# A gapless ring for expert weights, x parked in DRAM, and 32-slot matmuls ahead of 64-slot ones

### Which function is being tuned?

```python
h = rms_norm(x, ffn_pre_g[l])
if l % 2 == 0:
    f = swiglu(h, w_gate_d[i], w_up_d[i], w_down_d[i])            # D_FF = 2816
else:
    f = moe_swiglu(h, w_router[i], w_gate_e[i], w_up_e[i], w_down_e[i])
x = x + rms_norm(f, ffn_post_g[l])

def swiglu(h, w_gate, w_up, w_down):
    return (jax.nn.silu(h @ w_gate) * (h @ w_up)) @ w_down

# moe_swiglu: combine = softmax gates of the top 2 of 8 experts, zero elsewhere
for e in range(N_EXPERTS):                                         # D_FF_EXPERT = 3584
    out = out + combine[..., e:e + 1] * swiglu(h, w_gate[e], w_up[e], w_down[e])
```

### What was edited?

The sizes and places of the buffers change. The ring of the expert weights becomes one stretch of 43,520 words, in which pieces lie one behind another without gaps and the next round starts at word 0 when a piece would not fit (the first round has 45,568 words). It now covers the place of x and of the last norm's gains: x is written to the output tensor in DRAM after the attention of layer 1, and read back with the gains when the last piece over its place has been used. The first gate piece is loaded ahead of the weights of attention 1. The first sums are copied into the accumulator, where before it was zeroed and added to. The passes of 96-slot experts run the 32-slot matmuls of all 8 pieces first and the 64-slot ones behind them; down sums do so as well. The scratch memory of the software DMA queue goes from 16384 to 2048 bytes.

```diff
-RAW = 0
-HI = RAW + RING * SLOT
-LO = HI + RING * SLOT
-X = LO + RING * SLOT
-H = X + TT * D
+SCRATCH = 2048
+EARLY = (16384 - SCRATCH) // 4
+RAW_A = EARLY
+HI_A = RAW_A + 2 * SLOT
+LO_A = HI_A + 2 * SLOT
+RAW_B = LO_A + 5 * SLOT
+HI_B = RAW_B + 3 * SLOT
+RAW_C = HI_B + 3 * SLOT
+HI_C = RAW_C + SLOT
+LO_C = HI_C + SLOT
+RAW_AT = (RAW_A, RAW_A + SLOT, RAW_B, RAW_B + SLOT, RAW_B + 2 * SLOT, RAW_C)
+HI_AT = (HI_A, HI_A + SLOT, HI_B, HI_B + SLOT, HI_B + 2 * SLOT, HI_C)
+LO_AT = (*(LO_A + i * SLOT for i in range(RING - 1)), LO_C)
+X = LO_C + SLOT
+GPOST = X + TT * D
+FACC = GPOST + D
+H = FACC + TT * D
 GPRE = H + TT * D
-GPOST = GPRE + D
...
-RING_E = (0, 1, 6, 7, 12, 13, 14, 15, 2, 3, 8, 9, 16, 17, 4, 5, 10, 11)
-NRING = len(RING_E)
-assert NRING % 2 == 0 and all(b == a + 1 for a, b in zip(RING_E[0::2], RING_E[1::2]))
...
+EARLY_K, LATER_K = range(EARLY // SLOT), range(EARLY // SLOT, KD)
+RING_WORDS, RING_ONCE, RING_AGAIN = FACC, H, X
+LOAD_SEMS = 32
...
+    def place(loads, size, size_once):
+
+        at_word, sem_of, behind, count, live = {}, {}, {}, [0] * LOAD_SEMS, []
+        word, end, seen, last_on = 0, size_once, -1, [-1] * LOAD_SEMS
+        for i, (q, n, words) in enumerate(loads):
+            if word + words > end:
+                word, end = 0, size
+            over = [p for p in live if p[1] < word + words and word < p[2]]
+            behind[q] = max((p[0] for p in over), default=None)
+            seen = max([seen] + [p[0] for p in over])
+            live = [p for p in live if p not in over]
+            s = i % LOAD_SEMS
+            assert last_on[s] <= seen
+            count[s] += 1
+            for j in range(n):
+                at_word[q + j], sem_of[q + j] = word + j * (words // n), (s, count[s])
+                live.append((q + j, word + j * (words // n), word + (j + 1) * (words // n)))
+            last_on[s] = q + n - 1
+            word += words
+        return at_word, sem_of, behind, count
+
+    AT_WORD, LOADED, BEHIND, LOADS = place([load for x in range(EXPERTS) for load in loads_of(x)], RING_WORDS, RING_ONCE)
+    AT_WORD_AGAIN, LOADED_AGAIN, BEHIND_AGAIN, AGAIN = place(loads_of("again"), RING_AGAIN, RING_AGAIN)
+    LAST_OVER_X = max(q for q, word in AT_WORD.items() if word + SLOT > X and q > 3 * KD)
...
+            def after_attention(first, words):
+
+                def over(a, n):
+                    return first < a + n and a < first + words
+
+                if over(RAW_A, 2 * SLOT):
                     sp.wait_ge(piece_used, base + 8)
-                elif q == 2:
+                if over(HI_A, 2 * SLOT):
                     wait_full(sp, 1, "poolout")
-                elif q == 4:
+                if over(LO_A, 2 * SLOT):
                     wait_full(sp, 1, f"pT{HEADS - 1}")
-                elif q == 6:
+                if over(LO_A + 2 * SLOT, 3 * SLOT):
                     wait_full(sp, 1, f"a{HEADS - 1}")
                     sp.wait_ge(piece_used, base + 9)
-                elif q == 9:
+                if over(RAW_B + SLOT, SLOT) or over(HI_B, SLOT):
                     sp.wait_ge(piece_used, base + 10)
-                elif q == 11:
+                if over(RAW_B + 2 * SLOT, SLOT) or over(HI_B + SLOT, SLOT):
                     sp.wait_ge(piece_used, base + 11)
-                elif q == 13:
+                if over(HI_B + 2 * SLOT, 4 * SLOT):
                     wait_full(sp, 1, "o11")
-
-            def load_rows(x, e, kind, c):
+                if over(X, TT * D + D):
+                    sp.wait_ge(x_parked, 16 * TT)
+                    sp.wait_ge(chosen_ready, 1)
+
+            def ring_free(x, q, words):
+
+                if not isinstance(x, int):
+                    behind = BEHIND_AGAIN[q]
+                    wait_used(sp, x, -1 if behind is None else behind)
+                elif BEHIND[q] is not None:
+                    wait_used(sp, x, BEHIND[q])
+                else:
+                    after_attention(word_of(x, q), words)
...
+            load_rows(0, 0, "gate", 0, EARLY_K)
+            sp.wait_ge(gu_split, 2 * DCH)
+            sp.wait_ge(d_split, DCH)
+            attention_loads(1)
...
-                load_rows(visit, e_now, "gate", 0)
+                load_rows(visit, e_now, "gate", 0, range(KD) if visit else LATER_K)
...
+            wait_used(sp, EXPERTS - 1, LAST_OVER_X)
+            for t in range(TT):
+                sp.dma_start(x[:, t, :], out[0, t * P:(t + 1) * P, :]).then_inc(x_back, 16)
+            sp.dma_start(gpost[:, :], ffn_post_g[1, :].partition_broadcast(P)).then_inc(gpost_last, 16)
...
-                gains(gpost[:, :], ffn_post_g[layer, :], gpost_loaded)
                 if layer == 0:
+                    gains(gpost[:, :], ffn_post_g[0, :], gpost_loaded)
                     pool.wait_ge(h_ready, 2 * 2 * TT)
                     gains(gpre[:, :], attn_pre_g[1, :], gpre_loaded)
                     pool.wait_ge(x_updated, 2 * TT)
                     gains(gpost[:, :], attn_post_g[1, :], gpost_loaded)
                 else:
-
-                    nc.gpsimd.memset(facc[:, :, :], 0.0).then_inc(facc_zeroed, 1)
+                    for t in range(TT):
+                        pool.dma_start(out[0, t * P:(t + 1) * P, :], x[:, t, :]).then_inc(x_parked, 16)
...
-                    V_.tensor_tensor(facc[:, t, n * BK:(n + 1) * BK], facc[:, t, n * BK:(n + 1) * BK],
-                                     B_PAIR[n][:, :], ALU.add).then_inc(added, 1)
+                    total = facc[:, t, n * BK:(n + 1) * BK]
+                    if isinstance(before, int) and before == 0:
+                        V_.tensor_copy(total, B_PAIR[n][:, :]).then_inc(added, 1)
+                    else:
+                        V_.tensor_tensor(total, total, B_PAIR[n][:, :], ALU.add).then_inc(added, 1)
...
-            dve.wait_ge(gpost_loaded, 16 * 4)
+            dve.wait_ge(gpost_last, 16)
+            dve.wait_ge(x_back, 16 * TT)
...
-                return ring[slot_of(x, q)]
-
-            def project(x, kind, c, ks):
+                a = word_of(x, q)
+                return ring[:, a:a + SLOT]
+
+            def project(x, kind, c, ks, part):
 
                 xt = xt_of(x)
                 main, extra = (G_MAIN, G_EXTRA) if kind == "gate" else (U_MAIN, U_EXTRA)
                 w, rows = CHUNKS[c] // 4, CHUNKS[c] // (2 * P)
-                if wide(x):
-                    for k in ks:
+                if part == "extra":
+                    for k in ks if wide(x) else ():
...
-                for k in ks:
+                for k in ks if part == "main" else ():
...
-                for first in range(0, blocks, blocks // 2):
-                    ks = range(first, first + blocks // 2)
+                for ks in (range(blocks),):
...
-                    project(x, "gate", c, FIRST_K)
+                    project(x, "gate", c, range(KD), "extra")
+                    if not wide(x):
+                        project(x, "gate", c, FIRST_K, "main")
                     if before is not None:
                         turn_acts(*before)
-                    project(x, "gate", c, SECOND_K)
+                    project(x, "gate", c, range(KD) if wide(x) else SECOND_K, "main")
                     if before is not None:
                         sum_down(*before)
                     elif not (isinstance(x, int) and x == 0):
                         pe.wait_ge(aT_turned_ready, n)
-                    project(x, "up", c, FIRST_K)
+                    project(x, "up", c, range(KD), "extra")
+                    if not wide(x):
+                        project(x, "up", c, FIRST_K, "main")
                     pe.wait_ge(main_silu, n + 1)
                     if c == 0 and ahead_of:
                         pe.wait_ge(extra_silu, wide_before(x) * ECN + 1)
                         gather(ahead_of)
                     if c and not alone and x in SPREAD_IN:
                         scatter(SPREAD_IN[x], spread_before(x), 1)
-                    project(x, "up", c, SECOND_K[0:2])
+                    project(x, "up", c, range(6) if wide(x) else SECOND_K[0:2], "main")
                     if c == 0 and not alone and x in SPREAD_IN:
                         if ahead_of:
                             pe.wait_ge(xT_front, gather_no(x + 1) + 1)
@@ -2180,7 +2235,7 @@
                         scatter(SPREAD_IN[x], spread_before(x), 0)
                     if c:
                         turn_gates(x)
-                    project(x, "up", c, SECOND_K[2:])
+                    project(x, "up", c, SECOND_K[2:], "main")
...
-    nc = bacc.Bacc("TRN2", target_bir_lowering=False, num_devices=1)
+    nc = bacc.Bacc("TRN2", target_bir_lowering=False, num_devices=1, dynamic_dma_scratch_size=SCRATCH)
```

More of the change, by code:

```diff
@@ L100 @@
 JOBS, USES_BEFORE_UNITS = bank_plan()
-RAW = 0
-HI = RAW + RING * SLOT
-LO = HI + RING * SLOT
-X = LO + RING * SLOT
-H = X + TT * D
+SCRATCH = 2048
[15 more added lines that the diff above has]
+H = FACC + TT * D
 GPRE = H + TT * D
-GPOST = GPRE + D
-ET = GPOST + D
```

(123 more changed lines are left out.)

### Where does the old version spend its time?

One profiled execution on the slowest core, in us unless ns is written; L12 is line 12 of the kernel. 1 busy time (PEld: TensorE's weight loads), 2 busy tenths in 40 slices (PEclk: granted clock), 3 DMA queues, 4 the chain that ended last, 5 costly groups with the idle time before them and its releaser, 6 DMA issues. The chain is left out here.

```text
span 1254.2 us, 17330 instructions
## 1 busy us (share of the span) xinstructions
PE 1199.6 (96%) x7222; PEld 636.4 (51%) x7222; DVE 305.1 (24%) x514; ACT 265.7 (21%) x455; POOL 39.6 (3%) x73
## 2 busy tenths in 40 slices
PE   6999999998999999999999999899999989999996
PEld 6887888886888444334334333234433322433332
DVE  5686544546674200000000100100000010000102
ACT  5465443335462100000010010010000001001001
POOL 2300000001300000000000000000000000000000
PEclk9999999998998999999999999999999999999999
DMA  8528556523657789999999999999999999999994
GB/s 318 186 68 286 196 188 201 201 79 134 206 202 308 269 325 370 414 423 419 423 420 422 417 417 425 419 423 423 418 415 420 422 423 420 425 417 414 423 421 178
DMA packets 86414, 419.46 MB, mean 334 GB/s; under 512 B 6785, under 2 KB 29585, under 8 KB 63809
## 3 DMA queue, kind: packets, MB, share of 16 engines
q1 hardware_dynamic: 84224, 412.05, 82.0%
q0 software_dynamic: 1968, 5.80, 1.4%
q10 hardware_dynamic: 144, 0.52, 0.2%
HBM read 417.30 MB, written 1.05 MB: 334 GB/s over the span
## 5 line engine op out<-in xcount | busy, mean ns | idle before, releaser
L2079 PE MATMUL bank<-ring,xT 128*64 128x384 f32 (+1 forms) x2048 | 400.2, 543 | 0.1
L2079 PEld LDWEIGHTS bank<-ring,xT 128*64 128x64 f32 x2048 | 141.9, 137 | 250.3 <-issue 247.3
L2112 PE MATMUL bank<-ring,aT_main 128*64 128x512 f32 x896 | 198.3, 595 | 4.9 <-DMA ring<-in_w_down_e 4.9
L2112 PEld LDWEIGHTS bank<-ring,aT_main 128*64 128x64 f32 x896 | 62.4, 137 | 131.1 <-issue 121.2
L2072 PE MATMUL bank<-ring,xT 128*32 128x384 f32 (+1 forms) x1024 | 110.8, 559 | 14.4 <-DMA ring<-in_w_gate_e 7.7
L1660 PE MATMUL bank<-hi,eT_hi 128*128 128x512 f32 x176 | 70.4, 400 | 1.7 <-DVE eT_lo L1403 1.7
L2072 PEld LDWEIGHTS bank<-ring,xT 128*32 128x32 f32 x1024 | 28.0, 110 | 84.4 <-issue 55.9
L1664 PE MATMUL bank<-hi,eT_lo 128*128 128x512 f32 x176 | 68.8, 391 | 0.0
L1663 PE MATMUL bank<-lo,eT_hi 128*128 128x512 f32 x176 | 68.7, 390 | 0.0
L1576 DVE TENSOR_TENSOR facc<-facc,bank 128x512 f32<-128x512 f32 x16 | 11.0, 689 | 195.6 <-PE bank L2026 195.6
L1373 DVE TENSOR_TENSOR lo<-raw,hi 128x2048 fp32r<-128x2048 f32 x22 | 50.3, 2292 | 24.8 <-ACT hi L1001 24.8
(11 more groups left out here) (247 smaller groups left out, 1265.4 us busy)
## 6 DMA issues: line engine op xcount, KB each, us to landing
ring<-in_w_down_e SPq DMA_DIRECT2D x40, 2048.0 KB, 26.5
ring<-in_w_gate_e SPq DMA_DIRECT2D x64, 1024.0 KB, 21.7
ring<-in_w_up_e SPq DMA_DIRECT2D x64, 1024.0 KB, 22.9
ring<-in_w_gate_e SPq DMA_DIRECT2D x64, 768.0 KB, 23.7
ring<-in_w_up_e SPq DMA_DIRECT2D x64, 768.0 KB, 23.6
ring<-in_w_down_e SPq DMA_DIRECT2D x32, 1024.0 KB, 21.2
raw<-in_w_gate_d SPq DMA_DIRECT2D x11, 1024.0 KB, 5.4
raw<-in_w_up_d SPq DMA_DIRECT2D x11, 1024.0 KB, 8.0
```

The costliest lines, as they stand in the source:

```text
L2079: last = mm(main[s][j * MAIN:(j + 1) * MAIN, 0:w], xt[:, k, 0:MAIN], piece[:, (2 * j + s) * w:(2 * j + s + 1) * w], start=(k == 0), stop=( ...
L2112: last = mm(D_MAIN[j * MAIN:(j + 1) * MAIN, :], aT_main[:, a:a + MAIN], piece[:, (k % 2) * D + j * BK:(k % 2) * D + (j + 1) * BK], start=( ...
```

### How fast was the old version?

| what | value |
|---|---|
| time, median of 3 | 1253.77 us (1253.29 to 1258.42) |
| the profiled execution's own time | 1256.02 us |
| its span in the profile | 1254.2 us |
| mean granted TensorE clock | 0.983 |
| TensorE busy | 1199.6 us, 96% of the span |
| DMA over the whole span | 419.46 MB, mean 334 GB/s |

### What happened to the run time?

Change in run time: -0.35%.

| | kernel before | changed kernel |
|---|---|---|
| median of 20 runs | 1254.85 us (1250.19 to 1259.07) | 1248.9 us (1246.35 to 1258.0) |
| ratio, 95% interval | | 0.9965 (0.9948 to 0.9981) |
| span of the profiled run | 1254.2 us | 1248.7 us |
| start of the first 32-slot expert matmul | 414.4 us | 414.8 us |
| end of the last down sum | 1242.1 us | 1231.9 us |

The ratio says 4.4 us less (2.4 to 6.5); the medians differ by 5.95 us. The two last rows of the table hold the story: the expert stage ended 10.2 us earlier, and the tail behind it became 4.7 us longer.

The account below looks back on a forecast made before the run. The prediction took transfers as the tighter bound, with TensorE nearly full too: 1253.8 - 12.1 (larger ring) + 2 (longer 32-slot passes) = 1243.7 us, stated as 1244 us, range 1237 to 1254.

Parts of the forecast that it names:

- faster by over 0.5%: Whole kernel: outcome given a chance of 0.70, beside 0.21 for within 0.5% and 0.09 for slower by over 0.5%.
- transfers bind: Expert stage: transfers and TensorE both nearly full, transfers the tighter, with DMA share 1.01 at 417 GB/s from 500 us.
- each further word of ring is worth its time at 417 GB/s: Expert weight stream: 9,860 more useful words, 5.05 MB, fit into 15.8 idle us and end the stream about 12 us earlier.
- the way back of x and of the gains: Kernel end: 1.5 MB, 3.6 us, follows the last weights, hidden under 10.46 us of down matmuls and the final norm.
- the longer 32-slot passes give back 2 us: Expert passes: all eight 32-slot pieces first asks for pieces sooner and frees fewer mid-pass, costing 2 us.
- 12 of TensorE's 18.9 us of waits for transfers go: TensorE in the expert stage: waits of 7.7 + 6.3 + 4.9 = 18.9 us can lose 12 us, not much more.
- the smaller scratch of the software queue could slow attention: Both attention stages: scratch of 2048 bytes queues gain and table loads; part of the strongest slower case, about 1262 us.
- parking x goes into the idle stretch: Between 420 and 500 us, where DMA engines are not full: writing x out, 1 MB, 2.5 us, fits there.

### Why was the prediction wrong?

The main cause: the larger ring took 10.2 us off the expert stage, about as forecast, but 4.7 us of it came back at the end, since x and the gains, whose place the ring had taken, were read back only behind the last matmul. With the last round of the ring kept off the place of x, and nothing else altered, the kernel took 1243.8 us, against 1248.9 us for the change as it was made and 1254.9 us for the kernel before. The forecast was 1244 us, 9.8 us less than before; measured were 4.4 us by the ratio 0.9965 (5.95 us by the medians). The measured 1248.9 us lies inside the stated range of 1237 to 1254 us, but not for a reason that the prediction gave; it held "faster by over 0.5%" to be likely (0.70), and 0.35% was measured (0.19 to 0.52%).

- **That transfers bind, and that each further word of ring is worth its time at 417 GB/s: right.** The forecast was 12.1 us for 5.05 MB. The last down sum ended 10.2 us earlier with the change, and 13.5 us earlier (1228.6 against 1242.1) when the old order of the matmuls was put back, of which 0.7 us is an earlier start of the experts. By 500 us, 3.6 MB more had been moved than before with the change and 4.7 MB with the old order. With the ring cut from 43,520 to 34,816 words (4.46 MB, 10.7 us at that rate) the kernel took 1254.0 us, and with the full ring 1243.8 us, the order and an early way back of x being the same in both. From 500 us on, transfers ran at 417 to 422 GB/s in both kernels. The Trainium skill has 425 GB/s for a load of 16 MB from the software queue and 435 GB/s as the ceiling of the fabric (DMA: Bandwidth & Descriptors, Measured and Where 436 GB/s comes from); the trace, with loads from SyncE's queue, agrees with the first within 2%.
- **That the way back of x and of the gains (1.5 MB, 3.6 us) is hidden under TensorE's last 10.46 us of down matmuls: wrong, and this is the step that failed.** It took the loads to follow the last *weights*. They wait for the last piece that lies over x, and that piece was the very last: words 38,912 to 40,960, with x from 40,448 on, an overlap of 512 words. So the loads were issued at 1231.9 us, when the last down sum had ended. x landed 4.8 us behind its issue (median of two), the gains 6.8 us, and VectorE's first multiplication by the gains waited for them until 1239.65, 7.8 us behind the down sum; in the kernel before it began 2.9 us behind. The first two multiplications were done 9.1 us behind the down sum in place of 4.4, which is the 4.7 us. With the loads behind the last weights, as the prediction had it, they were hidden: the gains landed 2.6 us ahead of their first use, and the kernel took 1243.8 us. The forecast of 3.6 us for these bytes was also that of a full stream: alone and at the end, the three loads took 7.7 us from the first issue (1231.95) to the last landing (1239.63). The Trainium skill puts a fixed 2.0 us and bytes at 436 GB/s on a single transfer from the software queue (DMA: Bandwidth & Descriptors, Anatomy of one DMA), which for 1.57 MB in one transfer would be an estimate of 5.6 us; measured were 7.7 us for three from SyncE's queue.
- **That the longer 32-slot passes give back 2 us, since they ask for pieces sooner and let fewer go: about right, as far as the noise lets one see.** With the old order put back the kernel took 1247.1 us in place of 1248.9 (the intervals of the two ratios overlap), and the new order alone on the old ring took 1258.2 us in place of 1254.9 (ratio 1.0022, 1.0003 to 1.004, or 0.4 to 5 us). On the large ring the new order had 1.0 MB less by 500 us than the old one, or 2.4 us (its experts also started 1.1 us later). On the old ring the loads took in less between 420 and 460 us, 223 and 237 GB/s against 291 and 312, which fits pieces that are held longer; a start 2.6 us later has a part in it too.
- **That 12 of TensorE's 18.9 us of waits for transfers go: wrong as told, without harm to the sum.** They stayed at 18.0 us; what fell was the time in which TensorE was busy, from 807.6 to 797.6 us between the start of the experts and the last down sum. With the old order the waits fell to 10.7 us. The new order has fewer turns between 32-slot and 64-slot matmuls, and on the large ring the matmuls on ring pieces were busy for 746.9 us with it and 756.1 us with the old one. The Trainium skill says that a change of the tiling mode drains TensorE (TensorEngine Tiling (Array Packing), Key Properties), and the traces agree as far as this busy time goes. But where transfers bind, the 9.2 us mostly turned into waiting: 18.0 us of it in place of 10.7.
- **That the smaller scratch of the software queue could slow attention: it did not.** The first 32-slot expert matmul started at 414.8 us, before at 414.4.
- **That parking x goes into the idle stretch: not in its time.** The two writes were issued at 396.8 and 397.4 us and landed 8.6 and 11.7 us later, when the transfers were full already (share 1.01 from 400 to 410 us, also in the kernel before). No harm of it is seen: behind it, from 440 to 500 us, the transfers had room (0.81 and 0.92), and with x parked but a ring of 34,816 words the kernel took 1254.0 us, before 1254.9.

What stays open: the exact price of parking x and the gain of the first piece loaded early were not taken apart; both are in the 43.0 MB of the changed kernel. The starts of the expert stage differ between the traces by up to 4.7 us (412.3 us with the last round of the ring kept off x, 417.0 us with the new order alone), which is in the ends given here as well. TensorE's granted clock from 400 to 410 us differs with them: a mean of 0.72 and 0.81 of full speed (2.4 GHz) in the traces whose experts began at 412.3 and 413.7 us, and 0.50 (1.2 GHz) to 0.59 in the other four. Why it differed is not shown.

### What carries over to other kernels?

When transfers set the pace of a long stage and idle before it, buffer space is time: every MB that the ring can take before the stage is worth its bytes over the rate of the transfers (here 2.4 us for each MB), while faster matmuls mostly wait longer. When the space is borrowed from data that is needed again, look up which is the *last* use of that very place, and not when the stream of loads ends: 512 words of overlap with the last piece cost 4.7 us, and one other placement gave them back.

### What did the runs show of the hardware that had not been expected?

Three small loads at the end of an idle queue take far longer than their bytes at the rate of the stream. In the changed kernel 1.57 MB of x and gains took 7.7 us from the first issue to the last landing, which is 204 GB/s, where the stream had run at 420. The windows of that stretch show where the time lies:

```profile
1231.90:1233.80 1.90, 1.01 (x3) 0.56 (x4) 1.38 (x2) 0.00 (x0) 0.00 (x0) 1.00 0.49 80
1233.80:1237.40 3.60, 2.66 (x7) 0.88 (x5) 0.00 (x0) 1.38 (x4) 0.00 (x0) 1.00 0.98 387
1237.40:1239.70 2.30, 0.00 (x0) 0.00 (x0) 0.04 (x1) 0.00 (x0) 0.00 (x0) 0.92 0.10 30
```

For 3.6 us in the middle the engines were nearly full, at 387 GB/s. Some 1.9 us ahead of that and 2.3 us behind it they moved little, and the gains counted as landed only at the end.

With x and the gains read back early, the load of the gains was issued 26.4 us before the last down sum ended and landed 26.7 us after its issue, 2.6 us ahead of its first use at 1231.6: behind a queue full of weights its way is long, and even the early place left little room.
